# Dealing a prefix block's dense matmuls out to 14 visits in place of 18, in an eight-core hybrid attention and RWKV-7 layer

## The chip, the cores and the metric

The kernel runs on the 8 NeuronCores of one Trainium2 chip, which form two dies of four cores. Each core works for itself: no data pass between cores. The metric is the device time of the slowest core in microseconds (us). The median of three runs before the change is 1046.18 us (1045.98 to 1048.28).

## The reference

One step of a streaming encoder layer over a prompt of 2048 frames and a sample of 32 frames, model width 1024, in fp32:

```
h = rmsnorm(x, norm1_g)
proj = h @ w_in          # q | k | v | RWKV-7 features (14 x 128 columns) | 2 x 1024 gates
att = swa_prompt(q, k, v, attn_sinks)         # sliding window, chunks of 64
rw, S_new, shift_new = rwkv7_mix(p_rw, shift0, S0, mu_shift, ...)
...
xs = pf + (prev - pf) * mu                    # token shift
...
def step(S, inp):                             # one frame at a time, 8 heads of 64 x 64
    r_t, w_t, k_t, v_t, kk_t, a_t = inp
    sa = jnp.einsum('bhij,bhj->bhi', S, -kk_t)
    S = (S * w_t[:, :, None, :] + sa[..., None] * (kk_t * a_t)[:, :, None, :]
         + v_t[..., None] * k_t[:, :, None, :])
    return S, jnp.einsum('bhij,bhj->bhi', S, r_t)
...
merged = sum over branches of sigmoid(gate) * (branch @ w_branch);  x = x + merged @ w_out
x = x + (silu(h2 @ w_ffn_gate) * (h2 @ w_ffn_up)) @ w_ffn_down;     final rmsnorm
```

The state S is carried from frame to frame, so that it is the one part of the layer that cannot be split over the frames.

## The kernel before, in words

**Split.** Each core owns 256 frames of the prompt and computes everything for them. To have the state at its first frame, each core also goes through the 1792 frames in front (the prefix; zeros for the first cores), computing of them only what the state needs. The prefix is 7 **blocks** of 256 frames; a block is 2 **pairs** (a pair is two chunks of 64 frames, 128 frames).

**Three kinds of work for the prefix, on TensorE (PE):**

- The *dense* work of block b: 9 planes of 128 columns of `h @ w_in`, one per `Tile` ("P", b, i). A plane is 8 steps over the width (k = 0 to 7), each of 3 matmuls of 128x128 by 128x260 (high and low halves of an fp32 split: `hh,pw_hi`, `hl,pw_hi`, `hh,pw_lo`, all on line L782). That makes 24 matmuls to a plane and 216 to a block. The planes alternate between two PSUM banks; each is evacuated by a copy with scale on ScalarE (ACT, L1094) and, behind that, a token-shift multiply-add on VectorE (DVE, L1447), here called the *lerp*. A tile ("ms", b) sums the squares for the norm of block b and takes a bank in the same alternation (L724).
- The *inverse* of pair p, in `inverse()`: a chain of small matmuls in which each waits for the evacuation of the one ahead of it. Its steps in order are u, lk, tk, tv, tb, x2, p2, y4, p3, t, p4, nt, z1, z2, tt. The 16 matmuls of a step from x2 on stand on L804 (64x64 tiles). After p3, z1 and z2, DVE adds the product to a stored matrix (`grow`, L1641); after t, ACT copies it (L1191). Step t reads what the grow of p3 wrote, z2 what the grow of z1 wrote.
- The *chain* of the pair before, in `chain()`: xv (L940), then for each of its two chunks c: as (L959), sa (L966), up (L975 and L976). DVE adds as into `rhs` (L1691) and sa waits for it.

Ahead of the inverse of the next pair goes its *elementwise* part: on PE za (L827) and kn (L833); after kn, n1 on DVE (L1595), then on ACT a table load (L1030) and the Ln and Exp of n2 and n3 (L1136), then on DVE kkn, bb, at, bt and kt.

**What sets the order.** Nothing is scheduled at run time. Each stream of each engine is a Python generator that yields a *tag*; `run()` merges the streams of an engine by tag, and the engine then issues in that order, waiting on semaphores. A pair's period is `TP` = 44 tag units, cut into 11 `HOP`s of 4 units; tags only sort, the real length of a period is read from the trace. A dense tile has the tag of its first part and the tag `mid` of its second; between the two it yields (at step k = 4), so that PE does other work. `FILL` gives the 9 places of a period (in HOPs: 0.4, 2.4, 3.6, 4.6, 5.8, 6.6, 7.6, 8.6, 9.5) at which half a plane of 12 matmuls is done. Such a place is called a *visit*: 18 visits to a block, over the two periods that a block gets. Blocks 2 to 6 are computed between the steps of pairs 1 to 10, two periods to a block, called the block's **first** and **second** period here; block 0 is done before the first pair, block 1 has a schedule of its own (`FIRST_FILL`).

The tag of a tile's evacuation follows from `mid`: `x.end = mid + 1.5` for the ACT copy, 0.4 more for the lerp. So moving a plane moves its copy and its lerp in the orders of ACT and DVE too.

Of the kernel before, what the change touches and what calls it, by code (L numbers as in the profile page):

```python
# [19 lines left out]
XB = HALO + BT  # L20
NSC = NS // CORES
XF = CH + OWN + NSC + NS
# [12 lines left out]
PRE_PLANES = 9  # L35
# [1 line left out]
NA = NRW + 6  # L37
DOWN = (8, 8, 6)

FILL = ((0.4, 2.4, 3.6, 4.6, 5.8, 6.6, 7.6, 8.6, 9.5), (0.4, 2.4, 3.6, 4.6, 5.8, 6.6, 7.6, 8.6, 9.5))  # L40

FIRST_FILL = tuple(1.4 + 0.53 * i for i in range(2 * PRE_PLANES))
EVEN = tuple(0.35 + 11 / 15 * i for i in range(15))
# [30 lines left out]
TP = 44.0  # L74
HOP = TP / 11
# [6 lines left out]
def base(p):  # L82
    return 3 * TP + 20.0 + p * TP
# [16 lines left out]
class Steps:  # L100


    def __init__(self, lists):
        self.lists, self.first = lists, {}
        n = 0
        for u, names in lists.items():
            self.first[u] = n
            n += len(names)
        self.total = n
# [69 lines left out]
class Tile:  # L179


    def __init__(self, key, tag, n, parts, mid=None):
        self.key, self.tag, self.n, self.parts = key, tag, n, parts
        self.mid = tag + 1.4 if mid is None else mid
        self.end = tag + 0.5 if key[0] in ("sc", "vt", "tr", "pv") else self.mid + 2.8 * (len(parts) - 1) + 1.5 if key[0] not in ("Ba", "Br") else tag + 1.45


class Plan:


    def __init__(self):
        tiles = []

        def add(key, tag, n, parts):
            tiles.append(Tile(key, tag, n, parts))

        def halves(key, tags, n, parts):
            first = next(tags)
            tiles.append(Tile(key, first, n, parts, next(tags)))

        for b in range(NBLK):
            t0 = base(2 * b) - 3 * TP
            add(("ms", b), 0.5 if b == 0 else t0 - TP + (4.32 if b == 2 else 1.0) * HOP, XB, [None])
            tags = iter([t0 + TP * k + HOP * s for k in range(2) for s in FILL[k]] if b != 1 else [base(0) + HOP * s for s in FIRST_FILL])
            for i in range(PRE_PLANES):
                halves(("P", b, i), tags, XB, [None])
        t0 = base(PRE_PAIRS) - 3 * TP
        self.t_own = t0  # L210
        add(("ms", "F"), t0 - TP + 1.0 * HOP, XF, [None])
        tags = iter([t0 + TP * k + HOP * s for k, row in enumerate(OWN_FILL) for s in row])
        for i in range(NRW):
            halves(("A", i), tags, XA, [(U_A + i, range(KD))])
        for i in range(NRW, NA):
            halves(("A", i), tags, MT if i < NRW + 4 else XF, [(U_A + i, range(KD))])
        for n, (a, kv) in enumerate(ATT):
            t, i = t0 + TP * (3 + n // 2), n % 2
            for kind in ("sc", "vt", "tr", "pv"):
                if kind != "vt":  # L220
                    tiles.append(Tile((kind, a, kv), t + HOP * UNIT_FILL[kind][i], 512, [None]))
                elif kv == 0:
                    tiles.append(Tile((kind, a), t + HOP * UNIT_FILL[kind][i], 512, [None]))
        tags = iter([t0 + TP * (3 + n) + HOP * s for n, row in enumerate((*GATE_FILL, LAST_FILL)) for s in row])
        for i in range(2 * KD):
            halves(("G", i), tags, MT, [(U_G + i, range(KD))])
        self.t_b = t = base(NPAIRS) + 10.1 * HOP

        for d in range(KD):
            add(("Ba", d), base(NPAIRS) + HOP * BRANCH_FILL[d], MT, [(U_B + d // 2, range(4 * (d % 2), 4 * (d % 2) + 4))])  # L230
            add(("Br", d), t, MT, [(U_B + KD // 2 + d // 2, range(4 * (d % 2), 4 * (d % 2) + 4))])
            t += 1.5
        t = t + 3.0
        for d in range(KD):
            add(("W", d), t, MT, [(U_W + d, range(KD))])
            t += 3.0
        t = t + 1.0
        add(("ms", "2"), t + 2.97, MT, [None])
        for j in range(NFF):
            add(("Fg", j), t, MT, [(U_F + 2 * j, range(KD))])  # L240
            add(("Fu", j), t + 3.0, MT, [(U_F + 2 * j + 1, range(KD))])
            t += 6.0
        t = t + 3.0
        u = NU
        for d in range(KD):
            parts = []
            for n in DOWN:
                parts.append((u, range(n)))
                u += 1
            add(("D", d), t, MT, parts)  # L250
            t += 8.4
        self.units = u
        t = t + 3.0
        add(("ms", "3"), t, MT, [None])
        tiles.sort(key=lambda x: x.tag)
        self.tiles, self.by, self.freed = tiles, {x.key: x for x in tiles}, {}
        self.done, self.unit_end = {}, {}
        quanta, count, last = 0, {"A": 0, "V": 0}, {}
        first_late = min(i for i, x in enumerate(tiles) if x.tag >= self.t_b)
        for i, x in enumerate(tiles):  # L260

            late = x.tag >= self.t_b
            x.bank = LATE[(i - first_late) % len(LATE)] if late else i % 2
            x.before, last[x.bank] = last.get(x.bank), x
            for m, part in enumerate(x.parts):
                quanta += 1
                if part:
                    self.unit_end[part[0]] = quanta
            self.done[x.key] = quanta
            e = "A" if x.key[0] in ("G", "sc", "vt", "tr", "pv") or x.key in (("ms", "2"), ("ms", "3")) else "V"  # L270
            count[e] += 1
            self.freed[x.key] = e, count[e]
        self.before_full = self.done["P", NBLK - 1, PRE_PLANES - 1]
# [5 lines left out]
def hybrid_layer(nc, xpre, xfull, w, w_down, col, mats, masks, lora_in, kv_cache, st_in, shift_in,  # L279
                 y, st_p, st_s, shift, kv_own, kv_s):  # L280
    plan = Plan()
    with ExitStack() as ctx:
# [391 lines left out]
        def _(pe):  # L674
# [31 lines left out]
            def product():  # L706
                for x in plan.tiles:
                    kind, b, n = x.key[0], x.bank, x.n
# [3 lines left out]
                    if kind == "ms":  # L712
# [5 lines left out]
                        else:  # L718
                            i = NORMS.index(which)
# [9 lines left out]
                    for m, part in enumerate(x.parts):  # L729
                        if part:  # L730
                            u, ks = part
# [4 lines left out]
                        else:  # L736
                            ks = range(KD)
# [27 lines left out]
                        for i, k in enumerate(ks):  # L765
                            if x.key == ("W", 0):
                                pe.wait_ge(m_lo, k + 1)
                            if x.key == ("Fg", 0):
                                pe.wait_ge(r_lo, k + 1)
                            if i == 4 and len(ks) > 4:  # L770
                                yield x.mid + 2.8 * m
                                if kind == "P" and x.key[2] == 0:
                                    pe.wait_ge(n_lo, 2 * x.key[1] + 2)
                            if part:
                                hi, lo = (t[unit_buf[u]][:, 128 * k:128 * k + 128] for t in (wh, wl))
                            else:
                                hi, lo = (t[:, x.key[2], 128 * k:128 * k + 128] for t in (pw_hi, pw_lo))
                            kk_ = k + first
                            starts = m == 0 and i == 0
                            stops = m == len(x.parts) - 1 and i == len(ks) - 1  # L780
                            for a, (wt, mov) in enumerate(((hi, mv[0]), (hi, mv[1]), (lo, mv[0]))):
                                mm = pe.matmul(PS[:, b, 0:n], wt, mov[:, kk_, c0:c0 + n],  # L782
                                               start=starts and a == 0, stop=stops and a == 2)
                            if kind == "P" and x.key[2] == PRE_PLANES - 1 and i == 3:
                                mm.then_inc(p_mid, 1)
# [193 lines left out]
            def outputs():  # L979
                for p in OWNED:  # L980
# [39 lines left out]
                    pe.matmul(fourp(B_E)[:, :, 0:w_], mat[:, M_MEAN], sqo[:, :, 0:w_], start=True, stop=True).then_inc(oT, 1)  # L1020

            run(product(), elementwise(), inverse(), chain(), outputs())

        @block.scalar
# [890 lines left out]
```

## Time and profile before

| | |
|---|---|
| median of 3 runs | 1046.18 us (1045.98 to 1048.28) |
| the profiled execution's own time | 1046.73 us |
| its span on the slowest core (core 3) | 1045.0 us (1037.8 to 1045.0 over the 8 cores) |
| PE busy | 978.7 us, 94% of the span |
| DVE, ACT, POOL busy | 656.4, 517.3, 234.0 us (63%, 50%, 22%) |
| dense prefix matmuls (L782, `hh` and `hl`) | 1512 |

How to read it: a PE that is busy for 94% of the span sets the time nearly everywhere, but "busy" counts the profiler's model of a matmul's end; how fast PE really goes is seen from the distance between the starts of its instructions. In the rows below, a timeline row gives the start in us, the duration in us, the engine, the line, output<-inputs, shapes and count, and in brackets the idle time of that engine just before, with what ended it.

### The profile page before, as it was taken

The page shows a single profiled execution, that of the slowest core. Times are in us where ns is not written, and L with a number is a line of the kernel's source. Part 1 is how long each engine was busy: PE and PEld are TensorE (multiplying, and loading weights), DVE is VectorE, ACT ScalarE, POOL GpSimd, SP SyncE. Part 2 cuts the span into 40 slices and gives each one's busy share as a digit, 9 for nine tenths or more (in the row PEclk, how much of TensorE's full clock was granted, in tenths as well). Part 3 has the DMA queues.
Part 4 walks back from the last instruction along what each step waited for, and adds up shares of the span by engine and source line. Part 5 has one row for each costly group of instructions (what it writes and reads, how often), then busy time and mean ns, then how long its engine had stood idle before and what let it go on. Part 6 is the DMA issues. An engine that isn't in the chain of part 4 may idle for free.

```text
span 1045.0 us, 32536 instructions; the slowest of 8 cores (1037.8 to 1045.0 us)
## 1 busy us (share of the span) xinstructions
PE 978.7 (94%) x14661; PEld 910.3 (87%) x14661; DVE 656.4 (63%) x1099; ACT 517.3 (50%) x883; POOL 234.0 (22%) x214
## 2 busy tenths in 40 slices
PE   1989999999999999998899999999999899999996
PEld 1879999898989989887899988887888899999996
DVE  5574657557566666655656656775657867777533
ACT  5653644554454455435364636463445555555441
POOL 0220220221122022113020303030001245555441
PEclk9999999999999999998999999999999999999998
DMA  8110100101001001002212222111126745555561
GB/s 264 46 43 1 43 3 3 44 3 44 2 3 43 3 3 59 3 2 85 81 63 100 77 72 75 43 47 63 43 74 189 213 142 188 181 193 166 181 187 56
DMA packets 30858, 81.78 MB, mean 78 GB/s; under 512 B 3584, under 2 KB 13696, under 8 KB 30592
## 3 DMA queue, kind: packets, MB, share of 16 engines
q1 hardware_dynamic: 30720, 79.70, 24.4%
q8 instruction: 116, 1.90, 0.8%
q14 instruction: 22, 0.18, 0.1%
HBM read 77.98 MB, written 1.80 MB: 76 GB/s over the span
## 4 chain that ended last, share of the span: by engine, by line
PE 76%; DVE 11%; ACT 8%; issue 2%; DMA 2%; POOL 0%; SPq 0%; DVEq 0%; ACTq 0%
PE PS L782 44%; PE PS L804 14%; PE PS L966 3%; PE PS L827 2%; ACT L1030 2%; PE PS L833 2%; PE PS L796 2%; ACT wh L1053 2%; PE PS L872 1%; PE PS L975 1%; PE PS L959 1%; ACT ktl L1136 1%; PE PS L976 1%; PE PS L940 1%; DVE xr L1423 1%
## 5 line engine op out<-in xcount | busy, mean ns | idle before, releaser
L804 PE MATMUL PS<-slot,slot 64*64 64x64 f32 x5440 | 194.4, 221 | 6.8 <-ACT slot L1191 3.1
L1053 ACT ACTIVATE wh<-raw 128x1024 fp32r<-128x1024 f32 (+1 forms) x120 | 125.3, 1044 | 151.0 <-PE PS L782 144.5
L804 PEld LDWEIGHTS PS<-slot,slot 64*64 64x64 f32 x5440 | 173.4, 135 | 28.4 <-issue 5.8
L782 PE MATMUL PS<-hh,pw_hi 128*128 128x260 f32 x504 | 157.8, 313 | 8.9 <-DVE hl L1444 6.1
L1420 DVE TENSOR_TENSOR wl<-raw,wh 128x1024 fp32r<-128x1024 f32 (+1 forms) x86 | 106.2, 1234 | 71.8 <-ACT wh L1053 71.2
L782 PE MATMUL PS<-hl,pw_hi 128*128 128x260 f32 x504 | 143.6, 285 | 0.0
L782 PE MATMUL PS<-hh,pw_lo 128*128 128x260 f32 x504 | 143.2, 284 | 0.0
L782 PEld LDWEIGHTS PS<-hh,pw_hi 128*128 128x128 f32 x504 | 95.9, 190 | 18.8 <-issue 9.7
L1641 DVE TENSOR_TENSOR slot<-slot,PS 128x512 f32<-128x512 f32 x85 | 58.2, 684 | 72.6 <-PE PS L804 71.5
L782 PE MATMUL PS<-h2h,wh 128*128 128x260 f32 x352 | 100.2, 285 | 2.2 <-DVE h2l L1563 2.2
L782 PE MATMUL PS<-h2l,wh 128*128 128x260 f32 x352 | 100.0, 284 | 0.0
L782 PE MATMUL PS<-h2h,wl 128*128 128x260 f32 x352 | 99.9, 284 | 0.0
L782 PEld LDWEIGHTS PS<-hl,pw_hi 128*128 128x128 f32 x504 | 95.8, 190 | 2.9 <-issue 2.9
L782 PEld LDWEIGHTS PS<-hh,pw_lo 128*128 128x128 f32 x504 | 96.0, 190 | 0.0
L1390 POOL TENSOR_TENSOR wl<-raw,wh 128x1024 fp32r<-128x1024 f32 (+1 forms) x34 | 79.3, 2333 | 60.3 <-ACT wh L1053 60.3
L782 PE MATMUL PS<-hhf,wh 128*128 128x260 f32 (+2 forms) x288 | 92.4, 321 | 0.0
L782 PE MATMUL PS<-hlf,wh 128*128 128x260 f32 (+2 forms) x288 | 83.9, 291 | 0.0
L782 PE MATMUL PS<-hhf,wl 128*128 128x260 f32 (+2 forms) x288 | 83.9, 291 | 0.0
L1382 POOL TENSOR_TENSOR slot<-slot,mask 128x512 f32<-128x512 f32 x17 | 21.8, 1284 | 234.7 <-DVE slot L1636 234.7
L1191 ACT ACTIVATE slot<-PS 128x512 f32<-128x512 f32 x68 | 40.6, 597 | 61.1 <-PE PS L804 46.5
L782 PEld LDWEIGHTS PS<-h2h,wh 128*128 128x128 f32 x352 | 66.9, 190 | 2.4 <-DVE h2l L1563 2.4
L1094 ACT ACTIVATE rw<-PS,omu 128x256 f32<-128x256 f32 x63 | 29.7, 471 | 75.7 <-PE PS L782 75.7
(242 smaller groups left out, 2308.3 us busy)
## 6 DMA issues: line engine op xcount, KB each, us to landing
raw<-w SPq DMA_DIRECT2D x96, 512.0 KB, 4.1
raw<-w_down SPq DMA_DIRECT2D x16, 512.0 KB, 4.3
xr<-xpre SPq DMA_DIRECT2D x7, 1040.0 KB, 6.9
pw_raw<-w SPq DMA_DIRECT2D x9, 512.0 KB, 13.6
raw<-w_down SPq DMA_DIRECT2D x8, 384.0 KB, 3.9
xff<-xfull SPq DMA_DIRECT2D x1, 1424.0 KB, 6.4
xres<-xfull SPq DMA_DIRECT2D x1, 1040.0 KB, 9.3
y<-xres SPq DMA_DIRECT2D x8, 130.0 KB, 2.0
```

What stands on the lines that cost most here:

```text
L782: mm = pe.matmul(PS[:, b, 0:n], wt, mov[:, kk_, c0:c0 + n], start=starts and a == 0, stop=stops and a == 2)
L796: mm = pe.matmul(PS[half(c), B_I[par ^ c], at0 + CH * j:at0 + CH * j + CH], lhs[half(par), j, cols], rhs_[half(par), j, cols], start=True, ...
L804: mm = pe.matmul(PS[half(c), b, CH * h:CH * h + CH], lhs[half(c), h, :], rhs_(c, h), start=True, stop=True)
L827: mm = pe.matmul(PS[:, bk, PW * j:PW * j + PW], lora[rows, 0, 128 * j:128 * j + 128], x1s(p, 0, rows), start=True, stop=True)
L966: mm = pe.matmul(PS[half(c), B_RHS, CH * h:CH * h + CH], tt[i][half(c), h, :], rhs[half(c), h, :], start=True, stop=True)
L1053: act.activation(wh[i][:, 0:n], raw[raw_buf[u]][:, 0:n], ACT.Copy).then_inc(hi_done, 1)
L1094: act.activation(rw[blk % 2][:, i, :], PS[:, b, HALO:XB], ACT.Copy, scale=omu[:, i:i + 1]).then_inc(xs_a, 1)
L1191: act.activation(flat(out), PS[:, b, :], ACT.Copy).then_inc(iA, 1)
L1382: pool.tensor_tensor(sd_[:], sa_[:], masked(K_ID), ALU.add).then_inc(iG, 1)
L1390: pool.tensor_tensor(wl[i][:, 0:n], raw[raw_buf[u]][:, 0:n], wh[i][:, 0:n], ALU.subtract).then_inc(lo_done["G"], 1)
L1420: dve.tensor_tensor(wl[i][:, 0:n], raw[raw_buf[u]][:, 0:n], wh[i][:, 0:n], ALU.subtract).then_inc(lo_done["V"], 1)
L1641: dve.tensor_tensor(out[:], start[:], heads(b), ALU.add).then_inc(iV, 1)
```

## The change

The constant `FILL` goes. `VISITS` names 7 places of a period: the visits at 4.6 and at 8.6 are dropped. `CUTS` gives for each of the 9 planes the number of the visit at which it starts and the step k at which it breaks off to go on in the next visit. A plane may now break at k = 2, 4 or 6, and two planes meet in one visit. A block so has 14 visits: 12 matmuls in the first, 18 in each of the next eight, 12 in each of the last five, which makes 120 in the first period and 96 in the second (108 and 108 before). The tile ms moves from 1.0 to 0.3 HOP (for all blocks but 0 and 2, and for the own frames). Block 1 keeps its schedule. The number of instructions on PE, DVE and ACT is the same.

```
-FILL = ((0.4, 2.4, 3.6, 4.6, 5.8, 6.6, 7.6, 8.6, 9.5), (0.4, 2.4, 3.6, 4.6, 5.8, 6.6, 7.6, 8.6, 9.5))
+VISITS = (0.4, 2.4, 3.6, 5.8, 6.6, 7.6, 9.5)
+CUTS = ((0, 4), (1, 2), (3, 6), (4, 4), (5, 2), (7, 6), (8, 4), (10, 4), (12, 4))
...
-    def __init__(self, key, tag, n, parts, mid=None):
+    def __init__(self, key, tag, n, parts, mid=None, cut=4):
+        self.cut = cut
...
-            add(("ms", b), 0.5 if b == 0 else t0 - TP + (4.32 if b == 2 else 1.0) * HOP, XB, [None])
-            tags = iter([t0 + TP * k + HOP * s for k in range(2) for s in FILL[k]] if b != 1 else [base(0) + HOP * s for s in FIRST_FILL])
-            for i in range(PRE_PLANES):
-                halves(("P", b, i), tags, XB, [None])
+            add(("ms", b), 0.5 if b == 0 else t0 - TP + (4.32 if b == 2 else 0.3) * HOP, XB, [None])
...
+            tags = [t0 + TP * k + HOP * s for k in range(2) for s in VISITS]
+            for i, (v, cut) in enumerate(CUTS):
+                tiles.append(Tile(("P", b, i), tags[v] + 0.01 * i, XB, [None], tags[v + 1], cut))
...
-        add(("ms", "F"), t0 - TP + 1.0 * HOP, XF, [None])
+        add(("ms", "F"), t0 - TP + 0.3 * HOP, XF, [None])
...
-                            if i == 4 and len(ks) > 4:
+                            if i == x.cut and len(ks) > 4:
                                 yield x.mid + 2.8 * m
+                            if i == 4:
```

The order on PE before, in a block's first period from p3 to the visit behind as: p3, up, a visit of 12 dense matmuls (three of its rows stand), t, as, a visit.

```order
L804 MATMUL PS<-slot_97,slot_96 64x64 x16
L975 MATMUL PS<-vtok_112,ktok_108 64x64
L976 MATMUL PS<-sa,btok_106 64x64
...
L782 MATMUL PS<-hh,pw_hi 128x260
L782 MATMUL PS<-hl,pw_hi 128x260
L782 MATMUL PS<-hh,pw_lo 128x260
...
L804 MATMUL PS<-slot_99,slot_96 64x64 x16
L959 MATMUL PS<-st_117,at_90 64x64 x8
L782 MATMUL PS<-hh,pw_hi 128x260
```

The same place on PE now (these lines are 8 higher): p3, up, t, as, a visit.

```order
L812 MATMUL PS<-slot_97,slot_96 64x64 x16
L983 MATMUL PS<-vtok_112,ktok_108 64x64
L984 MATMUL PS<-sa,btok_106 64x64
...
L812 MATMUL PS<-slot_99,slot_96 64x64 x16
L967 MATMUL PS<-st_117,at_90 64x64 x8
L790 MATMUL PS<-hh,pw_hi 128x260
```

The visit that stood between up and t is gone; in the same way the one between up and z2 is.

The order on DVE before, in a block's first period from n1 (output `ktl`) on: n1, the grow of p3 (output `slot_99`), the two state updates after up, kkn, bb, a lerp (output `rw_74`).

```order
L1595 TENSOR_SCALAR ktl_94<-PS 128x512
L1641 TENSOR_TENSOR slot_99<-slot_97,PS 128x512
L1696 TENSOR_TENSOR st_117<-st_116,PS 128x256
L1700 TENSOR_TENSOR st_117<-st_117,pcol_124 128x256
L1574 TENSOR_TENSOR kk__88<-kk__88,ktl_94 128x512
L1578 SCALAR_TENSOR_TENSOR aa__87<-aa__87,kk__88 128x512
L1447 SCALAR_TENSOR_TENSOR rw_74<-PS,cst,rw_74 128x256
```

The same place on DVE now.

```order
L1603 TENSOR_SCALAR ktl_94<-PS 128x512
L1455 SCALAR_TENSOR_TENSOR rw_74<-PS,cst,rw_74 128x256
L1649 TENSOR_TENSOR slot_99<-slot_97,PS 128x512
L1704 TENSOR_TENSOR st_117<-st_116,PS 128x256
L1708 TENSOR_TENSOR st_117<-st_117,pcol_124 128x256
L1582 TENSOR_TENSOR kk__88<-kk__88,ktl_94 128x512
L1586 SCALAR_TENSOR_TENSOR aa__87<-aa__87,kk__88 128x512
```

The lerp of plane 1, whose second part was the visit at 4.6 and is now the visit at 3.6, has moved from behind bb to ahead of the grow of p3. In the second period a lerp stood between n1 and the grow before, and one does now.

The order on PE before at the start, in block 0, where 120 dense matmuls are ahead of the first row: za and ms, 12 dense matmuls, kn of pair 0, 84 dense matmuls, u of pair 0.

```order
L782 MATMUL PS<-hh,pw_lo 128x260
L827 MATMUL PS<-rw_74,lora 128x128 x8
L724 MATMUL PS<-sq,mat 128x260
...
L833 MATMUL PS<-ktl_94,mat 128x512
...
L796 MATMUL PS<-at_90,bt_92 64x64 x16
```

The same place now, with 120 dense matmuls ahead of ms, 18 between ms and za, 18 between za and kn, and 60 between kn and u.

```order
L790 MATMUL PS<-hh,pw_lo 128x260
L731 MATMUL PS<-sq,mat 128x260
...
L835 MATMUL PS<-rw_74,lora 128x128 x8
...
L841 MATMUL PS<-ktl_94,mat 128x512
...
L804 MATMUL PS<-at_90,bt_92 64x64 x16
```

So 156 dense matmuls stand ahead of kn of pair 0 where 132 stood.

## Rows read from the trace of the kernel before

**Rows 1.** Window, prefix: length, busy of PE, PEld, DVE, ACT, POOL; clock; DMA.

```profile
144.00:420.00 276.00, 272.86 (x5175) 250.63 (x5167) 175.56 (x326) 141.27 (x267) 52.36 (x63) 1.00 0.07 20
```

**Rows 2.** Waits of PE in the same 276 us: total, times, longest.

```profile
PE PS L966 <- DVE rhs L1691: 2.2, 4, 0.6
PE PS L804 <- ACT vtok L1191: 0.9, 4, 0.4
```

**Rows 3.** Timeline of PE around the visit at 8.6 of a first period.

```profile
282.62 0.28 PE L976 MATMUL PS<-sa,btok 64*64 64x64 f32 x2
282.82 0.39 PE L782 MATMUL PS<-hh,pw_hi 128*128 128x260 f32 x1
283.05 0.29 PE L782 MATMUL PS<-hl,pw_hi 128*128 128x260 f32 x1
...
284.26 0.28 PE L782 MATMUL PS<-hh,pw_lo 128*128 128x260 f32 x1
284.47 0.62 PE L804 MATMUL PS<-slot,slot 64*64 64x64 f32 x14
```

**Rows 4.** Timeline of PE, second period: kn, the visit at 4.6, t, sa.

```profile
301.06 1.13 PE L833 MATMUL PS<-ktl,mat 128*128 128x512 f32 x2
...
305.61 0.39 PE L782 MATMUL PS<-hh,pw_hi 128*128 128x260 f32 x1
...
307.25 0.97 PE L804 MATMUL PS<-slot,slot 64*64 64x64 f32 x26
...
312.14 1.14 PE L966 MATMUL PS<-rhs,tt 64*64 64x64 f32 x16 [0.56 <-DVE rhs L1691]
```

**Rows 5.** Timeline of ACT, second period: n2's table load, the dense copy.

```profile
302.94 1.28 ACT L1030 ACT_TABLE_LOAD   x1 [1.10 <-DVE ktl L1595]
...
305.52 0.46 ACT L1094 ACTIVATE rw<-PS,omu 128x256 f32<-128x256 f32 x1
```

**Rows 6.** Timeline of DVE, second period: n1, lerp, grow of p3, rhs.

```profile
302.22 0.69 DVE L1595 TENSOR_SCALAR ktl<-PS 128x512 f32<-128x512 f32 x1 [1.21 <-PE PS L833]
306.01 0.48 DVE L1447 SCALAR_TENSOR_TENSOR rw<-PS,cst,rw 128x256 f32<-128x256 f32 x1 [3.10 <-ACT rw L1094]
306.41 0.68 DVE L1641 TENSOR_TENSOR slot<-slot,PS 128x512 f32<-128x512 f32 x1
...
311.32 0.77 DVE L1691 TENSOR_TENSOR rhs<-rhs,PS 64x256 f32<-64x256 f32 x2
```

**Rows 7.** Timeline of PE, first period: kn, visit at 4.6, t, sa.

```profile
265.07 1.13 PE L833 MATMUL PS<-ktl,mat 128*128 128x512 f32 x2
...
269.62 0.39 PE L782 MATMUL PS<-hh,pw_hi 128*128 128x260 f32 x1
...
271.26 0.97 PE L804 MATMUL PS<-slot,slot 64*64 64x64 f32 x26
...
275.43 1.09 PE L966 MATMUL PS<-rhs,tt 64*64 64x64 f32 x16
```

**Rows 8.** Timeline of DVE, first period: grow of z2.

```profile
286.15 0.68 DVE L1641 TENSOR_TENSOR slot<-slot,PS 128x512 f32<-128x512 f32 x1
```

**Rows 9.** Timeline of PE, first period: tt.

```profile
287.19 0.51 PE L804 MATMUL PS<-slot,slot 64*64 64x64 f32 x10
```

**Rows 10.** Timeline of PE, start: kn of pair 0, za of pair 1.

```profile
45.67 1.13 PE L833 MATMUL PS<-ktl,mat 128*128 128x512 f32 x2 [0.72 <-ACT ktl L1136]
...
62.51 2.08 PE L827 MATMUL PS<-rw,lora 64*128 64x128 f32 x16 [2.71 <-ACT ktok L1191]
```

**Rows 11.** Timeline of PE: two longer waits, 32.90 and 487.62.

```profile
32.90 0.39 PE L782 MATMUL PS<-hh,pw_hi 128*128 128x260 f32 x1 [1.40 <-DVE rw L1447]
...
487.62 0.56 PE L966 MATMUL PS<-rhs,tt 64*64 64x64 f32 x6 [1.89 <-DVE rhs L1691]
```

**Rows 12.** Windows behind those waits; granted clock 0.71 and 1.00.

```profile
490.00:494.00 4.00, 4.00 (x47) 3.40 (x44) 1.38 (x2) 0.63 (x2) 1.27 (x1) 0.71 0.02 4
33.00:37.00 4.00, 4.00 (x34) 4.00 (x35) 0.64 (x3) 1.57 (x2) 0.00 (x0) 1.00 0.02 4
```

More of the change, by code:

```diff
@@ L204, in __init__ @@
             t0 = base(2 * b) - 3 * TP
-            add(("ms", b), 0.5 if b == 0 else t0 - TP + (4.32 if b == 2 else 1.0) * HOP, XB, [None])
-            tags = iter([t0 + TP * k + HOP * s for k in range(2) for s in FILL[k]] if b != 1 else [base(0) + HOP * s for s in FIRST_FILL])
-            for i in range(PRE_PLANES):
-                halves(("P", b, i), tags, XB, [None])
+            add(("ms", b), 0.5 if b == 0 else t0 - TP + (4.32 if b == 2 else 0.3) * HOP, XB, [None])
+            if b == 1:
+                tags = iter([base(0) + HOP * s for s in FIRST_FILL])
+                for i in range(PRE_PLANES):
+                    halves(("P", b, i), tags, XB, [None])
+                continue
+            tags = [t0 + TP * k + HOP * s for k in range(2) for s in VISITS]
+            for i, (v, cut) in enumerate(CUTS):
+                tiles.append(Tile(("P", b, i), tags[v] + 0.01 * i, XB, [None], tags[v + 1], cut))
         t0 = base(PRE_PAIRS) - 3 * TP
         self.t_own = t0
-        add(("ms", "F"), t0 - TP + 1.0 * HOP, XF, [None])
+        add(("ms", "F"), t0 - TP + 0.3 * HOP, XF, [None])
         tags = iter([t0 + TP * k + HOP * s for k, row in enumerate(OWN_FILL) for s in row])
```

## The prediction

> **What bounds the kernel now.** First the windows, then PE's waits, then the timelines of PE, ACT and DVE side by side, for one block's two periods. In the 276 us of the prefix that the window shows, PE is busy for 272.86 [rows 1], and of the idle rest the list of waits explains 3.1 us: four waits for `rhs`, of 0.6 at the longest, and four for the copy of `vtok` [rows 2]. So PE sets the time, and two things count: how much PE loses between one kind of matmul and the next, and whether a step finds its input ready. The second is where the order of ACT and DVE matters, since an engine works its list in order and a late item holds up what is behind it.
>
> The row to look at is the one where nothing seems to be wrong. In a second period step t starts at 307.25, right behind the visit at 4.6, which opened at 305.61, and PE shows no wait [rows 4]. But the grow of p3, which t reads, ran only from 306.41 to 307.09 [rows 6]. It was late: it stands behind a lerp on DVE (306.01), which waited 3.10 us for a copy on ACT [rows 6], and that copy (305.52) stands behind n2's table load, which started when n1 was done (302.94), and the Ln and Exp [rows 5]. n1 in turn starts at 302.22, behind kn at 301.06 [rows 4, 6]. So from the start of kn a chain over DVE, ACT, DVE of 307.09 - 301.06 = 6.03 us, with some 0.05 until PE goes on, ends at t. The visit at 4.6 covers its last 1.6 us exactly.
>
> **The change part by part.**
>
> *Fewer visits.* What does a visit cost beyond its matmuls? The last small matmuls in front of one start at 282.62 and 282.65, so a third would start at 282.68; the small step behind it starts at 284.47 [rows 3]. That is 1.79 us. Inside, eleven matmuls start between 283.05 and 284.26, 0.121 apart [rows 3]; twelve are 1.45 us. So going in and out costs 0.34 us. The least that could be put on it is the visit's own extent, 284.47 - 282.82 = 1.65, less 1.45, 0.20. I take 0.34, as it is the whole distance. Five blocks (2 to 6) lose four visits each: 20 x 0.34 = 6.8 us gained (at least 4.0). The dense matmuls themselves only move, at 0.121 each.
>
> The Trainium skill speaks for this term: its page TensorEngine Tiling (Array Packing), section Tiling Modes, says that changing the tiling mode drains TensorE, and the dense matmuls are 128x128 where the small ones are 64x64. By that rule alone the sum would be the 6.8 us just worked out from rows 3.
>
> *Step t in the second period.* The visit at 4.6 is gone; the lerp still stands ahead of the grow of p3. PE is free for t when it would have opened the visit, less the 0.1 that the switch took, 305.5; t can start at 307.09 + 0.05 = 307.14. A wait of 1.65 us. Behind it sa already waited 0.56 for `rhs` [rows 4], which hangs on the same chain (311.32 on DVE, behind the grow) [rows 6]; as t is 0.11 earlier than before and `rhs` is not, that wait grows to 0.67. 5 x 1.76 = 8.8 us lost. Put differently: from kn to sa takes 11.08 us as before, but no longer has 12 dense matmuls inside. What is queued behind t on PE is as, the visit at 5.8, p4 and sa, all later by the same.
>
> *Step t in the first period.* Here the change itself moves the lerp of plane 1 ahead of the grow of p3, and its copy on ACT behind n3's Exp. Before, t started 6.19 after kn (271.26 - 265.07) with a visit from 269.62 inside [rows 7]; so PE was free 4.45 after kn. Now the visit at 3.6 has 18 matmuls, 0.73 more: free at 5.18. The chain from kn is the one of the second period, 6.08. Wait 0.9 us; 5 x 0.9 = 4.5 us lost. sa, which came 10.36 after kn [rows 7], now comes 0.6 later with t and the 18 of the visit at 5.8, and `rhs` not before 10 after kn; no new wait.
>
> Bounds of these two: nothing, if the chain were shorter than the cover; I take the lengths as the rows have them, since every item of the chain is measured.
>
> *z2.* The visit at 8.6 goes too, but z1's grow has nothing in front of it, and up lasts as long as it: nothing, at most 0.1.
>
> *tt in the first period.* The grow of z2 ended at 286.15 + 0.68 = 286.83 [rows 8], tt started at 287.19 [rows 9], 0.36 to spare. From z1 to tt there are now 18 dense matmuls where there were 24, and one switch less: 0.73 + 0.34 = 1.07 less on PE. DVE has a lerp (0.4) less ahead of that grow, but still the sums of the norm's squares. 1.07 - 0.36 - 0.4 = 0.3 us wait, in four blocks (for the own frames' norm these sums stand elsewhere): 1.2 lost (0 to 2).
>
> *ms.* At 0.3 it stands ahead of the visit instead of between za and tv in the second period, so that za to x2 becomes as tight as in first periods, where x2 waits for `vtok` 0.9 / 4 = 0.22 us [rows 2]: 5 x 0.22 = 1.1 lost (0 to 2). Its copy on DVE goes ahead of the masks; those have 2 us to spare until x2.
>
> *Block 0.* 24 more dense matmuls (2.9 us) and one more switch are ahead of kn of pair 0: kn is 3.2 later. The dense work behind it is shorter by as much, but it isn't PE that ends this stretch: za of pair 1 waited 2.71 us for ACT, 62.51 - 45.67 = 16.84 after kn [rows 10]. What lies between is n1 to kt, the norm of block 1 and the copies, all started by kn. One lerp (0.4) of that chain is now ahead of kn. So za is 2.8 later (0 if that chain hung on something else, 3.2 at most).
>
> **Sum.** -6.8 + 8.8 + 4.5 + 1.2 + 1.1 + 2.8 = +11.6 us. The profiled execution took 1046.73 us: 1058.3. It was 0.55 above the median of the runs: **1057.8 us**.
>
> **Rivals.**
>
> A. *Faster.* The waits at t don't come and the saved switches stand: 1046.2 - 6.8 = 1039.4, with block 0's term 1042.2. For it: PE shows hardly a wait now, and twenty switches are real. Against: the grow at 306.41. It decides itself at the length of the chain from kn: if that were 4.5 us rather than 6.08 in second periods and 5.2 in first ones, no wait is left. Break-even is 1.36 us of new waits for a block; I count 2.7 at t alone.
>
> B. *Half of it.* Block 0's delay is taken up by PE's own waits later, tt and x2 don't wait, the waits at t come out a little shorter: -6.8 + 0.8 x 13.3 = +3.8, 1050.
>
> C. *The clock falls as well.* After a wait of 1.89 us at 487.62 [rows 11] the granted clock in the window behind was 0.71 [rows 12]: some 58% of 4 us at 1.2 in place of 2.4 GHz, 1.2 us lost. After a wait of 1.40 us it stayed at 1.00 [rows 11, 12]. The new wait of 1.65 lies between. If it costs 1.2 in all five second periods, less 0.67 where sa waits anyway, to 1.2: +2.6 to +6, 1060.4 to 1064. The Trainium skill's page TensorE: Matmul & The Clock Gate, section on psum-queue depth-cycling, says that short idling between groups of matmuls can make the clock swing; that the prefix with its waits of 0.6 has 1.00 throughout [rows 1] speaks against it for short ones.
>
> D. *Nothing.* Gain and loss cancel, which needs half the waits at t and nothing at the start; no row suggests it.
>
> **How the numbers follow.** Forecast 0.58 (1053 to 1062, its terms' bounds), C 0.15, B 0.12, A 0.11, D 0.04. Within 0.2% (2.1 us) of the time before a measurement of this kernel can't tell a change from none. Faster is A, 0.11; the same is D with the edge of B, 0.05; slower 0.84. The range leaves out A and the far end of C: 1046 to 1067.
>
> **What would show it.** On PE a wait of about 1.6 us at t (L812) for the grow (L1649) in the second period of each block and about 0.9 in the first; `rhs` waits of 0.6 to 0.7 as before; 20 switches less, each block's two periods longer by some 1.3 to 2 us; za of pair 1 near 65.3. Wrong it would be if the chain from kn to the grow of p3 is shorter than 6 us in the new trace, if t waits for nothing, or if the time between the end of block 0 and the first inverse hasn't moved.

## The result and the profile after

The changed kernel took 1062.51 us (median of four runs, 1060.08 to 1063.54) beside 1046.81 for the kernel before: a ratio of 1.0132 with a 95% interval of 1.0088 to 1.0177, so slower by 15.7 us by the medians and 13.8 by the ratio (9 to 19 by its interval). The forecast was 1057.8 and slower; the direction and the places were those named, three sizes were not.

All rows here are of core 3, whose rows stand for the kernel before. In this execution of the changed kernel the slowest core was core 1, with 1061.8 us; core 3 took 1051.8. PE's waits from 160 to 430 us (line, what it waited for; total, times, longest), which answer to [rows 2]:

```profile
PE PS L812 <- DVE slot L1649: 9.5, 11, 1.5
PE PS L974 <- DVE rhs L1699: 2.0, 3, 0.7
PE PS L812 <- ACT vtok L1199: 1.4, 7, 0.4
```

The first row is new: eleven waits for a grow. The timeline of PE shows them where they were expected. In a first period (answers to [rows 7, 9]): kn, the last up, t, the first visit behind as, tt, x2.

```profile
272.24 1.12 PE L841 MATMUL PS<-ktl,mat 128*128 128x512 f32 x2
...
277.26 0.33 PE L984 MATMUL PS<-sa,btok 64*64 64x64 f32 x4
278.33 0.97 PE L812 MATMUL PS<-slot,slot 64*64 64x64 f32 x26 [0.74 <-DVE slot L1649]
...
279.87 0.39 PE L790 MATMUL PS<-hh,pw_hi 128*128 128x260 f32 x1
...
295.72 1.15 PE L812 MATMUL PS<-slot,slot 64*64 64x64 f32 x32 [0.24 <-DVE slot L1649]
...
304.99 1.15 PE L812 MATMUL PS<-slot,slot 64*64 64x64 f32 x32 [0.15 <-ACT vtok L1199]
```

In a second period (answers to [rows 4]): kn, the last up, t, the visit behind as, sa.

```profile
236.61 1.13 PE L841 MATMUL PS<-ktl,mat 128*128 128x512 f32 x2
...
240.90 0.33 PE L984 MATMUL PS<-sa,btok 64*64 64x64 f32 x4
...
242.69 0.97 PE L812 MATMUL PS<-slot,slot 64*64 64x64 f32 x26 [1.46 <-DVE slot L1649]
...
244.24 0.39 PE L790 MATMUL PS<-hh,pw_hi 128*128 128x260 f32 x1
...
247.69 1.14 PE L974 MATMUL PS<-rhs,tt 64*64 64x64 f32 x16 [0.67 <-DVE rhs L1699]
```

t waits 0.74 and 1.46 us, sa still waits for `rhs` behind it. From kn to sa it is 11.08 us, to the hundredth what it was with twelve more matmuls inside [rows 4]. DVE in the next second period, whose kn is at 311.37 (answers to [rows 6]): n1, the lerp that waits for ACT, the grow of p3 behind it.

```profile
312.54 0.69 DVE L1603 TENSOR_SCALAR ktl<-PS 128x512 f32<-128x512 f32 x1 [1.21 <-PE PS L841]
316.32 0.49 DVE L1455 SCALAR_TENSOR_TENSOR rw<-PS,cst,rw 128x256 f32<-128x256 f32 x1 [3.10 <-ACT rw L1102]
316.73 0.68 DVE L1649 TENSOR_TENSOR slot<-slot,PS 128x512 f32<-128x512 f32 x1
```

That period also shows something the first did not. Windows of 5 us around t (length; busy of PE, PEld, DVE, ACT, POOL; granted clock; DMA):

```profile
316.00:321.00 5.00, 3.54 (x52) 3.43 (x53) 4.27 (x9) 2.96 (x7) 0.00 (x0) 0.66 0.00 0
240.00:245.00 5.00, 3.54 (x96) 3.33 (x91) 3.30 (x7) 4.17 (x9) 0.00 (x0) 1.00 0.01 3
```

Behind the same wait of 1.46 us the clock was at 2.4 GHz in one period and partly at 1.2 in the other; the t that should run 0.97 us as above took 1.53.

The start (answers to [rows 10]): on core 3 kn of pair 0 is 2.4 us later, za of pair 1 1.6 later behind a wait of 4.40. The cores differ here: in the kernel before kn of pair 0 starts between 44.5 and 47.5 us. As a mean over the cores kn of pair 0 is 3.6 later, za of pair 1 2.8 (62.7 and 65.5 us) and kn of pair 1 3.0.

```profile
48.09 1.12 PE L841 MATMUL PS<-ktl,mat 128*128 128x512 f32 x2 [0.44 <-ACT ktl L1144]
...
64.14 2.08 PE L835 MATMUL PS<-rw,lora 64*128 64x128 f32 x16 [4.40 <-ACT ktok L1199]
```

The best yardstick is the distance between the starts of kn, since it is the same on all cores to 0.1 us in nearly all periods. "First" is from a block's first kn to its second, "second" from there to the next block's, where the clock did not fall (the earliest second period, some 0.3 us longer than the others in every kernel, is left out). Some executions of most kernels were longer by some per cent, with one die at a lower clock, and times and ratios are those of the others. Each ratio is to runs of the kernel before on the same chip, whose median was 1046.5 to 1046.8; medians and ratios are formed separately and differ by up to 0.2%.

| kernel | first | second | block | time | ratio, interval |
|---|---|---|---|---|---|
| before | 36.0 | 36.65 | 72.65 | 1046.8 | |
| the change | 39.1 | 35.6 | 74.75 | 1062.5 | 1.0132 (1.0088–1.0177) |
| e1 lerps late | 38.4 | 35.0 | 73.4 | 1057.9 | 1.0110 (1.0091–1.0129) |
| e2 only the second | 39.1 | 35.0 | 74.1 | 1060.3 | 1.0146 (1.0127–1.0166) |
| e3 block 0 as before | 39.1 | 35.6 | 74.75 | 1058.7 | 1.0120 (1.0101–1.0138) |
| e4 before, lerp late | 36.0 | 36.0 | 72.0 | 1043.4 | 0.9973 (0.9963–0.9984) |
| f1 e1, rhs early | 38.4 | 34.3 | 72.7 | 1048.0 | 1.0005 (0.9982–1.0028) |
| f2 before, rhs early | 36.0 | 36.3 | 72.3 | 1043.3 | 0.9955 (0.9929–0.9981) |
| f3 all, 14 visits | 38.1 | 34.3 | 72.4 | 1043.3 | 0.9956 (0.9931–0.9982) |
| f4 all, 16 visits | 35.7 | 36.15 | 71.85 | 1039.9 | 0.9924 (0.9898–0.9951) |
| g1 f4, at late | 35.7 | 35.7 | 71.4 | 1039.6 | 0.9931 (0.9918–0.9945) |
| g2 f3, at late | 38.1 | 33.4 | 71.5 | 1040.8 | 0.9942 (0.9928–0.9956) |
| g3 before, block 0 in 14 | 36.0 | 36.65 | 72.65 | 1049.0 | 1.0033 (1.0009–1.0057) |
| g4 before, 16 visits | 36.0 | 36.5 | 72.5 | 1044.3 | 0.9975 (0.9965–0.9984) |

From kn to kn, first and second periods of 14 visits hold 126 and 90 dense matmuls, before and with 16 visits 108 and 108, so only the block compares across them.

### The profile page after: what moved, and what is told of

The parts are those of the page before. It is cut to its first block, busy times and chain, and to the rows that moved or that the text cites. A ratio compares the mean times of both kernels' runs of the same rounds, so it can differ in the third digit from the quotient of the medians.

```text
span 1061.8 us, 32536 instructions; the slowest of 8 cores (1051.8 to 1061.8 us)
## 1 busy us (share of the span) xinstructions
PE 981.7 (92%) x14661; PEld 915.4 (86%) x14661; DVE 653.0 (62%) x1099; ACT 516.4 (49%) x883; POOL 234.4 (22%) x214
## 4 chain that ended last, share of the span: by engine, by line
PE 72%; DVE 13%; ACT 10%; issue 2%; DMA 2%; POOL 0%; DVEq 0%; ACTq 0%; SPq 0%
PE PS L790 42%; PE PS L812 13%; PE PS L974 3%; ACT L1038 2%; PE PS L835 2%; ACT ktl L1144 2%; PE PS L841 2%; PE PS L804 2%; ACT wh L1061 2%; DVE slot L1649 1%; DVE sq L1442 1%; ACT zz__85 L1144 1%; PE PS L967 1%; PE PS L948 1%; DVE wl L1428 1%
## 5 line engine op out<-in xcount | busy, mean ns | idle before, releaser
L1455 DVE SCALAR_TENSOR_TENSOR rw<-PS,cst,rw 128x256 f32<-128x256 f32 x63 | 30.3, 482 | 85.5 <-ACT rw L1102 85.2
```

Of the source, the lines that this page charges most:

```text
L1455: return dve.scalar_tensor_tensor(out=out, in0=prev, scalar=cst[:, C_MU + i:C_MU + i + 1], in1=out, op0=ALU.mult, op1=ALU.add)
```

## The experiments

All kernels compute the whole of the reference; the edits move instructions only.

**e1, e2: is it the lerp ahead of the grow?** The theory behind them was the prediction's: take the lerp away, and t waits for nothing.

```diff
                 tiles.append(Tile(("P", b, i), tags[v] + 0.01 * i, XB, [None], tags[v + 1], cut))
+                if i in (1, 6):
+                    tiles[-1].end = t0 + TP * (i // 5) + 4.6 * HOP + 1.5
```

> The changed kernel, with the dense copy and the lerp of planes 1 and 6 (those that now end in the visit just ahead of t) put behind the grow of bb in DVE's and ACT's order; TensorE's order is that of the change. Theory (the waits of t on the slot that the delayed grow of z1 has yet to free are what the change costs): t waits for nothing in either period, the waits of 0.74 and 1.47 us are gone in blocks 2 to 6 (11.1 us), and sa's wait for rhs goes too, since rhs now stands behind a DVE without the lerp (0.87 us, 5 times); tt's 0.24 and x2's 0.16 stay. A block then takes 74.76 - 2.21 - 0.87 = 71.7 us from one kn to the next but one, under the 72.63 of before, and the time is 1062.5 - 15.4 = 1047, or down to 1043 if the clock's falls behind t go as well. Rival (the visits themselves cost what is lost: a plane's switch saves nothing or costs): the waits go, but the block stays at 74 or above and the time at 1055 or above. Rival (the wait only moves to the next reader of a slot, z2 or bb): t waits for nothing, another step waits 0.7 to 1.5, time 1058 to 1063.

(The grow that t reads is that of p3, not of z1 as this text has it.) Half of it held. t waits nowhere, and first periods gain 0.7 us. But the time is 1057.9, not 1047. In the second period the wait has moved on to sa, as the second rival said of another step. PE (the step ahead of sa, sa, two matmuls of the visit behind) and DVE (grow of p3, kkn, lerp, a scaling of the norm, at, bt, rhs) of e1:

```profile
317.33 1.15 PE L814 MATMUL PS<-slot,slot 64*64 64x64 f32 x32
319.91 0.27 PE L976 MATMUL PS<-rhs,tt 64*64 64x64 f32 x1 [1.44 <-DVE rhs L1701]
...
321.60 0.42 PE L792 MATMUL PS<-hl,pw_hi 128*128 128x260 f32 x1
321.82 0.42 PE L792 MATMUL PS<-hh,pw_lo 128*128 128x260 f32 x1
```

```profile
313.24 0.69 DVE L1651 TENSOR_TENSOR slot<-slot,PS 128x512 f32<-128x512 f32 x1 [1.90 <-PE PS L814]
...
314.93 0.68 DVE L1584 TENSOR_TENSOR kk__88<-kk__88,ktl 128x512 f32<-128x512 f32 x1
...
316.57 0.48 DVE L1457 SCALAR_TENSOR_TENSOR rw<-PS,cst,rw 128x256 f32<-128x256 f32 x1
316.97 0.48 DVE L1433 SCALAR_TENSOR_TENSOR xr<-xr,cst,rs 128x260 f32<-128x260 f32 x1
317.37 0.69 DVE L1588 SCALAR_TENSOR_TENSOR at<-kk__88,zz__85 128x512 f32<-128x512 f32 x1
317.97 0.68 DVE L1588 SCALAR_TENSOR_TENSOR bt<-aa__87,cc__86 128x512 f32<-128x512 f32 x1
...
319.09 0.77 DVE L1701 TENSOR_TENSOR rhs<-rhs,PS 64x256 f32<-64x256 f32 x2
```

kn is at 309.48, so rhs starts 9.6 and sa 10.4 us after it, with DVE working nearly without a gap from the grow on. PE would have been there at 317.33 + 0.98 = 318.31, 8.8 after kn. So the visit ahead of t covered not only the lerp but DVE's whole list up to rhs. And the matmuls behind sa are 0.22 apart, not 0.12:

```profile
320.00:324.20 4.20, 4.20 (x30) 3.85 (x32) 2.75 (x5) 0.59 (x1) 1.15 (x1) 0.59 0.02 4
```

Behind this wait the clock fell in 23 of the 32 second periods that can be read (four on each core); then the period takes 36.45 in place of 35.0.

> As the run before it, but for plane 6 alone: only the second period's lerp is put back. Theory: t of the second period waits for nothing and sa's rhs wait goes; t of the first period keeps its 0.74 us. Second minus first period of kn falls from 39.13 to 36.8 (1.47 and 0.87 less), the other stays at 35.63; the time is the changed kernel's less 5 x 2.34 = 11.7, about 1051, and 1048 if the clock's falls in second periods were brought on by that wait and go with it. Rival (the first period's wait does not cost its length, since it is given back later): the time is that of the run with both put back. Rival (the visits themselves cost): 1057 or above.

A miss, for the same reason: second periods went from 35.6 to 35.0, not by 2.3, and 16 of 32 have a fall. The text also looks for the gain in the wrong distance: t's wait of 1.46 lies behind a block's second kn, so the 39.1 in front of it stayed. Whether the time moved at all is unclear: it is below the change's by the medians, above it by the ratio. The theory that the lerp alone was the cause fell with these two.

**e3, g3: the start.** e3 gives the changed kernel the old block 0; g3 gives the kernel before the new one.

```diff
-            add(("ms", b), 0.5 if b == 0 else t0 - TP + (4.32 if b == 2 else 0.3) * HOP, XB, [None])
-            if b == 1:
-                tags = iter([base(0) + HOP * s for s in FIRST_FILL])
+            add(("ms", b), 0.5 if b == 0 else t0 - TP + (4.32 if b == 2 else 1.0 if b == 1 else 0.3) * HOP, XB, [None])
+            if b < 2:
+                tags = iter([base(0) + HOP * s for s in FIRST_FILL] if b else [t0 + TP * k + HOP * s for k in range(2) for s in FILL])
```

> The changed kernel, with block 0's planes in 18 visits and the moments of block 1 at their old place, as before the change. Theory: the start's part of the loss goes: kn of the third period, 2.9 to 3.7 us late in the changed kernel, comes again when it came before, za's wait for ktok falls from 4.39 to about 2.7, and the time is 1059 (3 to 4 less than the changed kernel). Rival (the start has room and the loss there is caught up by the end): within 1 us of the changed kernel.

> The kernel before, with block 0 alone dealt to fourteen visits and block 1's moments at their new place. Theory (the start's part is a term of its own): kn of the third period 2.8 to 3.6 later, the same at the end, 1049 to 1050.5. Rival (a delay at the start is taken up by later waits): within 1 us of the kernel before.

On the trace both held. The third kn, as a mean over the cores, is at 120.1 before, 123.8 in the change, 120.6 in e3, 123.1 in g3. So block 0 costs 3.0. The other 0.7 of the change is no loss: between the second kn and the third the change and e3 have 198 dense matmuls, the kernel before and g3 192, since the visits of block 2 in front of the third kn now do six more (0.73 us), which are saved later. In time, g3 is 2.4 us slower than the kernel before by the medians, 3.4 by its ratio; e3 is 3.9 faster than the change by the medians but only 1.3 by the ratios, whose intervals overlap. The distances behind are those of the kernels compared, so nothing in the prefix takes a late start up.

**e4, f2: what of this is in the kernel before?** Its sa waited 0.56 for rhs [rows 4]. e4 puts the lerp of plane 5 behind bb; f2 leaves the lerp and puts rhs ahead of at, bt and the scalings.

```diff
+                if i == 5 and b > 1:
+                    tiles[-1].end = t0 + TP + 4.6 * HOP + 1.5
```

> The kernel before, with the dense copy and lerp of plane 5 alone (blocks 2 to 6) put behind the grow of bb in the second period; the change's visits are not in it. Theory: sa's wait for rhs (0.56 us, five times) goes, since DVE reaches rhs one lerp sooner; nothing else moves: 1046.2 - 2.8 = 1043.5. Rival (the lerp behind bb is in the way of rhs there as well, or the wait moves to lk or za): within 1 us of the kernel before.

```diff
-                        yield ct(p, (1.6, 5.85)[c])
+                        yield ct(p, (1.6, 5.15 if p < PRE_PAIRS else 5.85)[c])
```

> The kernel before with the adds to rhs at the same new place, ahead of at, bt and the scalings; nothing else. Theory: sa's wait of 0.56 for rhs goes, five times 0.68 us with what the wait costs beyond its record; 1043 to 1044.5, as where its lerp was put behind bb. Rival: at and bt are late for u, within 1 us of the kernel before.

e4's second periods fell by the 0.65 that was expected; the time by 0.27%, which is the forecast 2.8 us. f2 gained 0.45%, though its second periods are only 36.3: rhs's wait is gone, and a smaller one of 0.4 for the transpose behind the grow of p4 has come, since at and bt now stand ahead of it. So more than half of f2's gain is not where it was forecast: four blocks give 1.3 us as a mean over the cores, and 2.5 lie between the twelfth kn and the fourteenth, where a wait for rhs of 1.04 in the kernel before is gone too. In every later kernel with rhs early that wait is gone as well.

**f1: the same place in the changed kernel.** e1 with f2's edit.

> The changed kernel with the lerps of planes 1 and 6 behind bb, as in the first run of these, and on top of it the adds to rhs put ahead of at, bt and the norm's scalings in DVE's order, right behind bb. In the run without that, sa waited 1.44 us for rhs in second periods and the clock fell behind it in most blocks. Theory (the visit ahead of t was the cover of DVE's whole list from kn to rhs, which is 10.4 us long with the lerp out of it, not of the lerp alone): with 1.9 us of at, bt and scalings behind rhs, rhs ends 8.3 us after kn and sa can start 8.8 after kn, so no wait and no fall; a block is 38.4 + 33.5 = 71.9 us, against 72.63 before and 74.76 in the changed kernel. The time is the one before, less 3.7 for the blocks, with 3.6 for the start: 1046 to 1047. Rival (the visits' own cost is not saved, the waits are only where it shows): second periods stay at 35 or above, time 1052 or above. Rival (at and bt, now later, hold up u): a wait of 0.5 or more at u, 1049 to 1052.

The wait of 1.44 and all falls are gone, and with them 11 us by the ratios, 10 by the medians. The time is 1048.0, a microsecond above its range, with second periods 0.8 us above the forecast. The remainder is the wait for that transpose again, here 0.85: DVE has at (317.16), bt and two scalings, then the grow of p4 and the transpose.

```profile
317.16 0.68 DVE L1588 SCALAR_TENSOR_TENSOR at<-kk__88,zz__85 128x512 f32<-128x512 f32 x1
317.76 0.69 DVE L1588 SCALAR_TENSOR_TENSOR bt<-aa__87,cc__86 128x512 f32<-128x512 f32 x1
318.36 0.88 DVE L1433 SCALAR_TENSOR_TENSOR xr<-xr,cst,rs 128x260 f32<-128x260 f32 x2
319.28 0.69 DVE L1651 TENSOR_TENSOR slot<-slot,PS 128x512 f32<-128x512 f32 x1
320.00 0.71 DVE L1656 STREAM_TRANSPOSE slot<-slot 128x512 f32<-128x512 f32 x1
```

```profile
320.77 1.15 PE L814 MATMUL PS<-slot,slot 64*64 64x64 f32 x32 [0.85 <-DVE slot L1656]
```

**f3, f4: fourteen visits or sixteen.** Both have rhs early, the old start and the norm's sums ahead of the grow of z1. f3 keeps the change's visits with late lerps; f4 keeps the visit between up and t and drops only the one between up and z2. Of the lines below, the first pair is in both, the others are in f4 alone.

```diff
-"add": t + 8.6 * HOP
+"add": t + 7.6 * HOP
...
-VISITS = (0.4, 2.4, 3.6, 5.8, 6.6, 7.6, 9.5)
-CUTS = ((0, 4), (1, 2), (3, 6), (4, 4), (5, 2), (7, 6), (8, 4), (10, 4), (12, 4))
+VISITS = (0.4, 2.4, 3.6, 4.6, 5.8, 6.6, 7.6, 9.5)
+CUTS = ((0, 4), (2, 4), (4, 4), (6, 6), (7, 4), (9, 4), (11, 4), (13, 4), (14, 2))
```

> The changed kernel with all that the runs so far point at: the lerps of planes 1 and 6 behind bb, rhs ahead of at and bt, block 0 in 18 visits with block 1's moments at their old place, and the sums of the norm's squares ahead of the grow of z1 (tt waited 0.24 for the grow of z2, which stands behind them). Theory: 2.8 less than with the start as in the change, and 0.3 in each of four blocks: 71.6 us per block, 1042 to 1043.5. Rival (the switches are worth nothing): not below the kernel before with rhs alone moved, 1044.

> As the run before it, but the visit between up and t stays, in both periods: the planes of a block are dealt to 16 visits, twelve of 12, four of 18, and only the visit between up and z2 is gone; the lerps are not moved, block 1's and the later moments stand at their old place, rhs ahead of at and bt. Theory (a visit ahead of z2 covers nothing, one ahead of t covers DVE's list): a switch gives 0.28 us, so a block is 72.63 - 0.68 (no rhs wait) - 0.56 = 71.4, no new wait, time 1040 to 1041.5. Rival (a switch gives nothing): 72.0 per block and 1043 to 1044, as the kernel before with rhs moved. Rival (z2 waits for the grow of z1 once the visit is gone): a wait at z2 of 0.3 or more, 1044 or above.

f3's time came in its range, but with the transpose's wait still in it (72.4 per block, not 71.6); moving the sums took tt's wait away (38.4 to 38.1). Its rival is not excluded, since its time, 1043.3, is f2's. f4's time came just below its range, 0.76% below the kernel before, though its blocks are 71.85 and not 71.4: a wait of 0.4 for the transpose is left. That both times are no worse than expected while the blocks are is luck: the forecasts left out what early rhs gains behind the blocks, as in f2.

**g1, g2: at and bt later.** They and the scalings move behind the transpose, and the scalings stand closer together. g1 has f4's sixteen visits, g2 f3's fourteen.

```diff
-                    yield et(p, 5.7)
+                    yield et(p, 6.5 if p < PRE_PAIRS else 5.7)
...
-"h": t + TP + 5.2 * HOP
+"h": t + TP + 6.55 * HOP
...
-                        yield norm_tag(b, "h") + (0.55 * HOP * k if i else 0)
+                        yield norm_tag(b, "h") + ((0.55 if b == 2 else 0.42) * HOP * k if i else 0)
```

> The sixteen visits of the run before, with at and bt of the prefix pairs behind the transpose that follows the grow of p4, and the norm's scalings behind them: in the run before, the step behind the visit after sa waited 0.4 us for that transpose in each second period. Theory (DVE's order sets which step waits; what is needed last belongs last): the 0.4 goes, second minus the next first period 35.7 instead of 36.1, 1038 to 1039. Rival (at and bt, later still, now delay the grow of z1 or u): 1040 or above.

> The fourteen visits of the change with lerps late, rhs early, block 0 as before and the sums early, and at, bt and the scalings later as in the run above. Theory: the wait of 0.9 for that transpose in second periods (3.4 us in four of them) goes, five times 1.0: 71.4 us per block, 1038.5 to 1040, level with sixteen visits; the two visits ahead of t are then worth what they cost, since a switch saved there is lost again in the overlap of t with as. Rival (the visit ahead of t still covers more of DVE's list): another wait of 0.4 or more in second periods, 1041 or above.

Blocks of 71.4 and 71.5: the waits went as expected, and from 160 to 430 us PE of both waits for nothing but `vtok` (g1, then g2):

```profile
PE PS L813 <- ACT vtok L1200: 0.9, 4, 0.4
PE PS L815 <- ACT vtok L1202: 1.3, 7, 0.4
```

The times, 1039.6 and 1040.8, came 0.6 and 0.8 above their ranges. What the record shows for it is the start: from the first kn to the second it is 31.0 and 31.2 us as a mean over the cores, 29.7 in f4, and za of pair 1 waits 4.34 in place of 2.71 on core 3. g1 has the lowest median, f4 the lowest ratio; they are level within their intervals. At t the two forms can be compared without a wait. The visit ahead of t in g1 (last up, the visit, t, next visit), then the same place in g2 without it (last up, t, as, next visit):

```profile
268.40 0.33 PE L985 MATMUL PS<-sa,btok 64*64 64x64 f32 x4
268.66 0.39 PE L791 MATMUL PS<-hh,pw_hi 128*128 128x260 f32 x1
...
270.31 0.97 PE L813 MATMUL PS<-slot,slot 64*64 64x64 f32 x26
...
271.85 0.39 PE L791 MATMUL PS<-hh,pw_hi 128*128 128x260 f32 x1
```

```profile
272.57 0.33 PE L987 MATMUL PS<-sa,btok 64*64 64x64 f32 x4
272.78 1.15 PE L815 MATMUL PS<-slot,slot 64*64 64x64 f32 x32
273.87 0.68 PE L970 MATMUL PS<-st,at 64*64 64x64 f32 x16
274.48 0.39 PE L793 MATMUL PS<-hh,pw_hi 128*128 128x260 f32 x1
```

3.45 us with twelve dense matmuls, 1.91 without: 1.54 less, of which the matmuls, done elsewhere, take back 12 x 0.121 = 1.45. Going in and out is worth 0.09 here, not 0.34. Up to the start of t it is worth more: 1.91 with the visit and 0.21 without, 1.70 less, so 0.25 is gained. But t and as then take 1.70 instead of 1.54. Behind a visit the first rows of as come between the last of t (26 matmuls in a row, not 32); without one they stand apart. At z2 the last two groups of up start at 291.73 and 291.85 in the changed kernel and z2 follows 0.13 behind the second; before, the visit lay between, and the time from the last up group to z2 was 1.85 [rows 3]. 1.72 less, so 0.27 is gained, and nothing is lost behind it:

```profile
291.85 0.28 PE L984 MATMUL PS<-sa,btok 64*64 64x64 f32 x2
291.98 1.15 PE L812 MATMUL PS<-slot,slot 64*64 64x64 f32 x32
```

**g4: the visit ahead of z2 alone.** The sixteen visits on the kernel before, nothing else moved.

> The kernel before with sixteen visits in blocks 2 to 6 (only the one between up and z2 gone), and nothing else moved. Theory: two switches of 0.28 in each of five blocks, 2.8 us, less tt's wait behind the norm's sums (0.31 in four blocks, 1.2); the 0.56 for rhs stays: 1045 to 1045.8. Rival (a switch is worth nothing): 1047.5 or above. Rival (z2 waits): 1048 or above.

1044.3, 0.25% faster; 0.7 us better than the range. z2 does not wait; tt does, 0.2, and rhs's 0.56 stays. The kernel is faster, but its blocks show little of it: 72.5 against 72.65, as tt's wait takes back what first periods gain. From the third kn to the twelfth the cores gain 1.2 us in the mean. Another 2.1 lie between the twelfth kn and the thirteenth, 41.2 us in place of 43.3, where the granted clock was 0.99 as a mean over the cores and 0.92 in the kernel before. Whether the edit brought that higher clock was not tested.

## Why the prediction was right, and where it was off

*Where the time went* was right: t waits for the grow of p3 in both periods, 0.74 and 1.46 where 0.9 and 1.65 were forecast, with `rhs` behind it at 0.67 as forecast; tt 0.24 (0.3), x2 0.15 (0.22), z2 nothing. The chain from kn to that grow is what the rows said: it ends 317.41 - 311.37 = 6.04 after kn, beside 6.03.

*The step that failed is the size of the first term.* Twenty switches at 0.34 gave -6.8. The ten ahead of z2 gain 0.27 each and the ten ahead of t 0.09: -3.6. The 0.34 took it that without a visit the small step would start 0.06 behind the start of the last group of up, as a third matmul of that group would; z2 starts 0.13 behind it. At t the lower bound of 0.20 did not hold either, since the overlap with as goes with the visit; the one visit that was measured was not like the other kind. The Trainium skill's page TensorEngine Tiling (Array Packing), section Tiling Modes, says that a change of tiling mode drains TensorE; the trace agrees, with 0.25 up to the start of t and 0.27 at z2.

At t itself the errors cancel, which is luck. A first period was to lose 0.9 - 0.34 = 0.56 there and a second 1.76 - 0.34 = 1.42; they lose 0.70 - 0.09 = 0.61 and 1.43 + 0.11 - 0.09 = 1.45.

*ms and x2* cost 0.31 in a block, not 0.22. From the last small step ahead of za (`mat,ktl`) to the visit behind x2, before and after:

```profile
290.31 0.66 PE L863 MATMUL PS<-mat,ktl 128*128 128x128 f32 x4
...
296.48 0.39 PE L782 MATMUL PS<-hh,pw_hi 128*128 128x260 f32 x1
```

```profile
298.85 0.66 PE L871 MATMUL PS<-mat,ktl 128*128 128x128 f32 x4
...
306.06 0.39 PE L790 MATMUL PS<-hh,pw_hi 128*128 128x260 f32 x1
```

That is 6.17 and 7.21, of which six more dense matmuls are 0.73.

*The start* came out: za of pair 1 is 2.8 later as a mean over the cores, as forecast, and block 0 costs 3.0 by the second kn and by g3.

*The clock* was rival C, and it holds in part: 13 of the 32 second periods in the changed kernel have a fall, none before. One costs 0.65 there, since the 0.67 that sa would wait lies inside it; about two of five on a core, 1.3 us. The time, 1062.5, lies just above the forecast's own band (1053 to 1062) and within C's (1060.4 to 1064), but C asked for a fall in all five second periods; what the falls do not give comes from the terms named here. The Trainium skill's page TensorE: Matmul & The Clock Gate, section on psum-queue depth-cycling, says that short idling between groups of matmuls can make the clock swing; here it did after waits of 1.44 to 1.46, in some periods, and not after one of 0.85.

The sum with these sizes: -3.6 for the switches; five times 1.43 + 0.70 = +10.7 at t (3.34 and 2.61 us from the last up to the visit behind as, less the 1.91 of g2); +0.6 for sa; +1.2 tt; +1.6 ms and x2. These make +10.5 for five blocks, 2.1 for each, as the table has it (74.75 and 72.65). With +3.0 for the start and +1.3 for the clock it is +14.8. The last kn, near 700 us, is 14.9 later as a mean over the cores. The time, which is the slowest core's, is 15.7 later by the medians and 13.8 by the ratio, so nothing of size is left over: from that kn to the end it is 356.8 us before and 357.0 after, as a mean over the cores.

*What the reasons lacked.* The prediction said that the lerp ahead of the grow makes t wait. e1 shows that without it sa waits 1.44 instead; f1 that it is rhs's place behind at, bt and the scalings; g1 and g2 that with DVE's order mended both forms run without those waits. So the cover that the visit gave was for DVE's list as it was ordered. With those waits gone, dropping a visit ahead of t is worth the 0.09 read above. The blocks of g2 and g1 (71.5 and 71.4) do not show it, since g2 also has the change's ms: three of its seven waits for `vtok` are those of x2 in first periods, and with ms they cost the 0.31.

Rival A (faster) needed a chain of 4.5 us; it was 6.04. Rivals B and D are out by the interval.

## What to carry to other kernels

Work that seems to cost a switch of mode may be the cover of another engine's list: add up, from the event that starts it, everything that engine has queued up to each result that is waited for, not only to the first. Taking one item out of such a list moves the wait to the next result; reordering by when each result is needed takes it away. Measure the price of a switch at the very place where it is to go.

## What the runs showed that was not expected

A wait of 1.46 us ahead of small 64x64 matmuls and one of 1.44 ahead of sa and a visit left the clock at 2.4 GHz in some periods and not in others of the same kernel and core: falls in 13 and 23 of 32. The same stretch at low clock costs 1.45 us net (36.45 less 35.0) where nothing behind it waits, and 0.65 where a wait lies inside it. What decides between the periods stays open.
